# A hybrid attention/mLSTM decoder step: gates, convolution and memory rows moved into the projections beside them

**Profile.** One profiled execution on the slowest core, in us unless ns is written; L12 is line 12 of the kernel. 1 busy time (PEld: TensorE's weight loads), 2 busy tenths in 40 slices (PEclk: granted clock), 3 DMA queues, 4 the chain that ended last, 5 costly groups with the idle time before them and its releaser, 6 DMA issues.

```text
span 2256.1 us, 30064 instructions
## 1 busy us (share of the span) xinstructions
PE 1997.9 (89%) x13010; PEld 1877.3 (83%) x13010; DVE 969.0 (43%) x1668; ACT 432.5 (19%) x805; POOL 91.4 (4%) x89
## 2 busy tenths in 40 slices
PE   5998888998377697868998789899999999999997
PEld 5996658998367456768897569899999999999997
DVE  7223762246565445458224113533333433333344
ACT  2004660001321034003103320300000000000016
POOL 3000002000121020000000000000000000000000
PEclk8999999999688699889999999999999999999999
DMA  4205601110054485103303231111111111111112
GB/s 148 97 28 210 243 21 38 40 44 10 15 205 150 151 374 195 56 28 114 92 19 131 105 110 46 38 41 36 45 56 37 37 48 46 46 35 53 43 38 80
DMA packets 166005, 189.03 MB, mean 84 GB/s; under 512 B 15927, under 2 KB 153687, under 8 KB 161178
## 3 DMA queue, kind: packets, MB, share of 16 engines
q1 hardware_dynamic: 164378, 154.19, 20.9%
q10 hardware_dynamic: 1536, 33.56, 3.9%
HBM read 170.95 MB, written 50.33 MB: 98 GB/s over the span
## 4 chain that ended last, share of the span: by engine, by line
PE 49%; DVE 2%; ACT 2%; issue 1%; DMA 0%; DVEq 0%; ACTq 0%
PE psum L253 43%; PE psum L1960 2%; PE psum L1632 1%; ACT scratch L1653 1%; PE psum L1750 1%; DVE weights_lo L210 0%; DVE scratch L1690 0%; PE psum L1763 0%; DMA weights_raw<-in_w_cv_dram 0%; PE psum L1788 0%; PE psum L1621 0%; ACT wide L1812 0%; DVE weights_hi L208 0%; PE psum L1936 0%; PE psum L1581 0%
## 5 line engine op out<-in xcount | busy, mean ns | idle before, releaser
L253 PE MATMUL psum<-x_hi,weights_hi 128*128 128x384 f32 (+1 forms) x2136 | 483.1, 335 | 56.0 <-DVE x_lo L291 23.5
L253 PE MATMUL psum<-x_lo,weights_hi 128*128 128x384 f32 (+1 forms) x2328 | 521.3, 332 | 0.0
L253 PE MATMUL psum<-x_hi,weights_lo 128*128 128x384 f32 (+1 forms) x2136 | 477.5, 332 | 0.0
L208 DVE CAST weights_hi<-weights_raw 128x1024 fp32r<-128x1024 f32 (+1 forms) x138 | 92.0, 667 | 833.0 <-PE psum L253 819.4
L253 PEld LDWEIGHTS psum<-x_hi,weights_hi 128*128 128x128 f32 x2136 | 371.6, 192 | 63.0 <-issue 51.1
L253 PEld LDWEIGHTS psum<-x_lo,weights_hi 128*128 128x128 f32 x2328 | 405.2, 191 | 0.0
L253 PEld LDWEIGHTS psum<-x_hi,weights_lo 128*128 128x128 f32 x2136 | 371.2, 191 | 0.0
L210 DVE TENSOR_TENSOR weights_lo<-weights_raw,weights_hi 128x1024 fp32r<-128x1024 f32 (+1 forms) x138 | 161.7, 1172 | 4.7
L1876 ACT ACTIVATE scratch<-scratch 128x1088 f32<-128x1088 f32 x22 | 24.5, 1114 | 419.8 <-DVE scratch L1890 419.8
L253 PE MATMUL psum<-hidden_hi,weights_lo 128*128 128x384 f32 (+1 forms) x432 | 95.2, 328 | 0.0
L253 PE MATMUL psum<-hidden_hi,weights_hi 128*128 128x384 f32 (+1 forms) x432 | 95.2, 328 | 0.0
(11 more groups left out here) (341 smaller groups left out, 2423.7 us busy)
## 6 DMA issues: line engine op xcount, KB each, us to landing
weights_raw<-in_w_in_dram SPq DMA_DIRECT2D x28, 512.0 KB, 3.7
work<-in_cache_win_k_dram SPq DMA_DIRECT2D x6, 2048.0 KB, 12.9
work<-in_cache_win_v_dram ACTq DMA_DIRECT2D x6, 2048.0 KB, 13.3
weights_raw<-in_w_gate_dram SPq DMA_DIRECT2D x22, 512.0 KB, 3.8
weights_raw<-in_w_up_dram SPq DMA_DIRECT2D x22, 512.0 KB, 3.7
weights_raw<-in_w_down_dram SPq DMA_DIRECT2D x24, 384.0 KB, 3.4
weights_work<-in_cache_mem_k_dram SPq DMA_DIRECT2D x8, 1024.0 KB, 4.9
work<-in_cache_mem_v_dram SPq DMA_DIRECT2D x8, 1024.0 KB, 11.7
```

Of the source, the lines that this page charges most:

```text
L208: nc.vector.tensor_copy(whi[:, w, 0:nk, :], raw[:, w, 0:nk, :]).then_inc(w_high, 1)
L253: mm = nc.tensor.matmul(PS[:, 3 * s + c, 0:n], w[:, slot, k0 + k], x[part][:, k0 + k, t0:t0 + n], start=(k == 0 and w is whi and part == 0 ...
```

**Old kernel.**

- median of 3 runs: 2257.61 us (2256.64 to 2257.64)
- the profiled execution's own time: 2258.22 us
- its span, first to last instruction: 2256.1 us
- mean granted TensorE clock: 0.944
- busy: TensorE, VectorE, ScalarE, GpSimdE: 1997.9, 969.0, 432.5, 91.4 us

**Computes.**

```python
z = rmsnorm(x, g_mix) @ w_in                      # attention q,k,v | qk_pre | mv | mo | mi | mf
att = combine_groups(dilated attention of 8 heads)
qk  = silu(causal_conv(qk_pre, conv_w, conv_b))   # width 4, per channel
ig, lf = mi + b_ig, log_sigmoid(mf + b_fg)        # 8 heads
# mLSTM in chunks: cumulative sum of lf, running maximum, scores q k^T times exp(...), state C, n, m
ml  = sigmoid(mo + b_og) * mlstm(qk, mv, ig, lf)
h   = x + [rmsnorm(att) | rmsnorm(ml)] @ w_out
mem_k, mem_v = rmsnorm(mem) @ w_ck, rmsnorm(mem) @ w_cv   # 256 memory tokens
h   = h + CrossAttn(rmsnorm(h), mem_k, mem_v); h = h + SwiGLU(rmsnorm(h)); y = rmsnorm_final(h)
```

**Modification.**

1. ml_proj: five of the ten tables (`ml_early_loads`) are loaded behind the first two qk weights; the convolution state is turned ahead of the qk blocks; biases and softplus run before them, the scans and rows of the gates with qk blocks 0 to 3, `conv_block` with qk 4 to 7 and mv 0 to 3, the samples' convolution after mv 3, the sigmoid of mo k after its take. The samples' rows are turned on TensorE between mv and mo.
2. conv_state and conv are gone as stages. gates is one interleaved stage: v and k tiles are turned in turns into two banks each, the columns go in between, three copies take them in place of nine.
3. Scores: one matmul per head, on 64 partitions (row group 0 or 64), 128 columns; `qz` and its GpSimdE copies are gone; `head_sel` and `gu` are used on 8 partitions. Heads lie in the order even, odd (`place`).
4. Output projection: `split_at` stands behind the takes; memory tokens are loaded behind the third weight block, turned on TensorE after blocks 2 and 3, copied on VectorE in iterations 3 and 4, their highs and lows made there too. The stages out and mem_turn end without barriers.
5. Semaphores are shared (`pool_made`, `y_stored`).

```diff
+        def ml_early_loads(sp):
+            sp.wait_ge(out_stored, 16 * mark["kv"])
+            sp.wait_ge(o_ready, len(UNITS))
+                for dst, src in ((restart[0:H], A["restart"]), (b_ig), (b_fg), (state_mlstm_m), (state_conv)):
+                    sp.dma_start(dst, src).then_inc(ml_early, 16)
...
+        def mix_turn_tensor(pe):
+            def v(g):
+                if g >= 2: pe.wait_ge(ct_taken, 3 + g - 1)
+                ... 4 transposes of mv into PS[0:n, g % 2]
+            def k(g):
+                if g >= 2: pe.wait_ge(kt_taken, g - 1)
+                ... 4 transposes of qk into PS[0:n, 2 + g % 2]
+            def columns():
+                pe.wait_ge(gate_rows, ROWS_READY)
+                ... 9 transposes of rows4
+                pe.wait_ge(ml_landed, 16 * 5)
+                ... 4 matmuls pair_sel x dkrow
+            v(0); v(1); k(0); columns()
+            for g in range(1, TT):
+                k(g)
+                if g + 1 < TT: v(g + 1)
+            tails()
...
         def scores_tensor(pe, c, n):
             t0 = c * P
-            pe.wait_ge(qz_ready, 2 * c + 2)
             for p in range(NP):
-                nc.tensor.matmul(bank2(n, p // 2, 1)[:, 2 * (p % 2):2 * (p % 2) + 2], qk[:, NP + p, t0:t0 + n],
-                                 q_part(c, n)[:, 2 * p:2 * p + 2], start=True, stop=True)
+                for e in range(2):
+                    rows = slice(HD * e, HD * e + HD)
+                    nc.tensor.matmul(PS[0:n, e, p * P:p * P + n], qk[rows, NP + p, t0:t0 + n], qk[rows, p, t0:t0 + n],
+                                     start=True, stop=True, tile_position=(HD * e, 0))
...
         def out_tensor_halves(pe):
                 products(1, (xhi, xlo), NP, CHUNKS, ..., (n0 + j) % 2, 0).then_inc(z_ready, 1)
+                if j in (2, 3):
+                    mem_turn_tensor(pe, (2 * j - 4, 2 * j - 3))
...
         def out_vector_halves(dve):
             for j in range(KB):
-                split_at(dve, n0 + j + 2 if j + 2 < KB else NB["mk"] + j + 2 - KB) if j else None
                 dve.wait_ge(ml_half_ready, j + 1)
                 ...
                 nc.vector.tensor_tensor(XT[:, j], XT[:, j], out_part[:, 1], ALU.add).then_inc(z_taken, 1)
+                split_at(dve, n0 + j + 2 if j + 2 < KB else NB["mk"] + j + 2 - KB)
+                if j in (3, 4):
+                    mem_turn_vector(dve, (2 * j - 6, 2 * j - 5))
+                if j in (5, 6):
+                    for k in range(4 * j - 20, 4 * j - 16):
+                        low(dve, mem_T, mhi, mlo, k, NMEM, G_MEM, J["mem"][2])
                 if j: add_square(dve, nacc, j - 1, N, J["cross"][0])
...
+        def mem_turn_tensor(pe, groups):
             pe.wait_ge(mem_landed, 16)
+            for g in groups:
+                if g >= 2:
+                    pe.wait_ge(mem_taken, g - 1)
+                ... 4 transposes into PS[:, 6 + g % 2], then mem_turned
...
+            for j in range(2 * NP):                       # VectorE, ml_proj
+                split_at(dve, NB["qk"] + j + 2)
+                take(dve, qk, j, NB["qk"] + j, nr, None, CHUNKS)
+                if j < NP: gate_steps[j](dve)
+                else: conv_block(dve, j - NP)
+            for j in range(NP):
+                split_at(dve, NB["mv"] + j + 2)
+                take(dve, mv, j, NB["mv"] + j, nr, None, CHUNKS)
+                conv_block(dve, NP + j)
+            conv_vector(dve)
+            for j in range(NP):
+                if j + 2 < NP: split_at(dve, NB["mo"] + j + 2)
+                if j == 0: dve.wait_ge(conv_used, 2 * NP + 1)
+                if j == 2: dve.wait_ge(out_stored, 16 * mark["conv_rows"])
+                take(dve, sig_o, j, NB["mo"] + j, nr, None, CHUNKS)
```

More of the change, by code:

```diff
@@ L665, in ml_tables @@
                                  (state_rows[0:DB * 3], A["state_conv"].rearrange("b j c -> (b j) c"))):
+                    sp.dma_start(dst, src).then_inc(ml_early, 16)
+        def ml_tables(sp):
+            sp.wait_ge(phase_done, 4 * PH["ml_proj"])
+            with nc.allow_non_contiguous_dma(reason="small tables"):
+                for dst, src in ((head_sel[0:H].rearrange("p a b -> p (a b)"), A["head_sel"]),
+                                 (pair_sel[0:H].rearrange("p a b -> p (a b)"), A["pair_sel"]),
+                                 (causal, A["causal"]), (sample_causal[0:NS], A["sample_causal"]),
+                                 (batch_sel[0:NS], A["batch_sel"])):
                     sp.dma_start(dst, src).then_inc(ml_landed, 16)
@@ new lines, in gate_sums_vector, with gate_maxima_vector @@
+        def gate_sums_vector(dve):
+            chain = chains["dve"]
+            dve.wait_ge(gexp, 1)
+            chain(nc.vector.scalar_tensor_tensor(out=gf[0:H], in0=gf[0:H], scalar=0.0, in1=gm[0:H],
+                                                 op0=ALU.min, op1=ALU.subtract))
+            nc.vector.tensor_tensor_scan(gb[0:H], restart[0:H], gf[0:H], 0.0, ALU.mult, ALU.add)
+        def gate_maxima_vector(dve):
+            nc.vector.tensor_tensor_scan(gm[0:H, 0:SEQ], gf[0:H, 0:SEQ], gi[0:H, 0:SEQ], NEG, ALU.add, ALU.max)
+            for b in range(DB):
+                t = slice(SEQ + b * DT, SEQ + (b + 1) * DT)
+                last = nc.vector.tensor_tensor_scan(gm[0:H, t], gf[0:H, t], gi[0:H, t], mrow[0:H, NC + b:NC + b + 1],
+                                                    ALU.add, ALU.max)
+            chains["dve"](last)
@@ new lines, in mix_turn_scalar, with take @@
+        def mix_turn_scalar(act):
+            chain = chains["act"]
+            def take(g):
+                n = P if g != TT - 1 else NS
+                act.wait_ge(ct_turned, 3 + g + 1)
+                nc.scalar.activation(v1[0:n, g, :].rearrange("p (h d) -> p h d", h=H)[:, :, 0:HD],
+                                     PS[0:n, g % 2, :].rearrange("p (h d) -> p h d", h=H), ACT.Copy).then_inc(ct_taken, 1)
+            for g in range(6):
+                take(g)
+            act.wait_ge(cols_taken, 3)
@@ L1473, in out_loads @@
                 sp.dma_start(XT[:, j, :], XT_DRAM[:, j * N:(j + 1) * N]).then_inc(xt_back[j // 4], 16)
-            proj_load(sp, w, 8, NB["out"], start=2)
+            proj_load(sp, w, 3, NB["out"], start=2)
+            mem_load(sp)
+            proj_load(sp, w, 8, NB["out"], start=3)
         def out_tensor_halves(pe):
@@ L2363, in _ @@
                     att_squares_pool(pool)
-                elif name == "out":
+                    conv_x_pool(pool)
+                elif name == "mem_proj":
                     ml_squares_pool(pool)
```

415 lines of the change are left out of this document (198 added, 217 removed).

**Forecast.** TensorE, busy 89% of the span, was taken as the bound, gains lying where it idles. 43.3 + 6 + 23.3 + 11.3 - 1.0 = 82.9 off 2258.22 gave 2175.3, as median 2174.7 us; range 2161 to 2190.

**Effect.** Faster: a run takes 3.7% less time than it did.

The changed kernel takes **2174.7 us** (median of four runs, 2170.3 to 2176.5) against 2257.6: ratio 0.963, interval 0.9613 to 0.9646. The forecast was 2174.7. The profiled execution took 2176.5, with 2174.6 of span, 81.5 less than the span of before. That the sum came out to the tenth is luck: the terms behind it were off by up to 5 us, in both directions, as the rest of this text shows.

The account below looks back on a forecast made before the run.

Parts of the forecast that it names:

- A: From last projection matmul to first chunk: 61.7 us before, 18.4 after, a gain of 43.3 (bounds 39.5 to 45).
- M: Start of the mixed stage behind the projections; columns done at M+4.0, tables at M+4.2, decays taking 1.9 to M+6.1.
- B: Chunks and sample stage: scores on row groups 0.4 us less per chunk, first chunk 3.0; gain 6 (0 to 11).
- rival 2: Scores on row groups win nothing, by changes of form or more chunks at 1.2 GHz: 2183 us; chance 0.09.
- The 3.0 us of the first chunk: First chunk's scores and masks no longer at 1.2 GHz, as TensorE comes from turns: about 3.0 of its 10.8 us.
- C: Output projection, six blocks: 82.1 in place of 105.4 us, a new 5.4 us wait behind block 3 included; gain 23.3.
- D: Memory rows, from last output block to first take of w_ck: 27.2 us before, +16 after; gain 11.3 (9 to 13).
- Hiding: VectorE has at most 8.1 of 12.0 us per projection block with the moved work, so TensorE does not wait.
- rival 5: Slower than before, VectorE bounding the 16 projection blocks from 12.0 us of work per block: 2260 and more; chance 0.01.
- Rivals 1: Turns do not bring the clock up in the stage behind the projections: 8 us worse, 2183; chance 0.07.
- Rival 4: The stall behind block 3 of the output projection is hidden or small: 8 us better, 2167; chance 0.07.
- a loss of 1.0: Sample rows turned on TensorE between mv and mo lie on the path: 1.04 us for 8 such transposes.

Follow-up runs that it names:

- before_row_scores: The kernel before with scores on row groups and without GpSimdE's padded q, masks staying on 128 partitions: 2242.9 us, ratio 0.9941.
- before_split_moved: The kernel before with one edit: in the output projection each weight split stands behind the take of the same block's second half; 2221.1 us, ratio 0.9843.
- mem_turn_after: The changed kernel with the memory rows' turning, highs and lows all behind the output projection again, splits in their new place: 2171.3 us, ratio 0.9618.
- conv_twice: The changed kernel with the arithmetic of each conv_block on VectorE done twice with the same result: 2179.0 us, ratio 0.9652.
- full_scores: The changed kernel with the old full-width scores on zero-padded q written by GpSimdE, masks staying on 8 partitions: 2189.4 us, ratio 0.970.

**Why the prediction was right, and where it was not.**

**A, 39.9 against 43.3.** The mechanism and the handover were right (2.8 us from the last matmul to the stage, forecast 2.75; decays at M+4.4, forecast M+4.2). The step that failed is the clock: I let it be low up to M+6.1 and high behind, as if a clock only rises. In fact it began high and could fall, for 0, 3.5 or 10 us of the same code, which gives 17.6 to 21.9. The forecast of 18.4 is inside that, and the bound of 39.5 for the gain was nearly touched by the trace. The rate of 0.183 us per turn that I took for the low clock came from a stretch that had both levels; at 1.2 GHz it is 0.215, a group of four in 0.86. A second, smaller miss: the wait before v8 was 1.3, not 0.6; the load of ScalarE's table alone takes 1.28 there, and my sum had no figure for it.

**B, 1.0 against 6.** The term that was mis-sized most, and two errors lie over each other. The weight loads of the scores take 0.97 us in place of 1.59, not 1.2, so row groups are worth more than forecast; my rival reading, that a drain at each change of form eats the gain, is not borne out (cycles of 10.4 against 10.8 to 10.9 at the same clock; TensorE's weight loads are idle for 0.28 us ahead of the scores, 0.29 before the change). The drain itself is what the page "TensorEngine Tiling (Array Packing)" of the Trainium skill states in section Key Properties; it gives no length, and these rows show none that costs. But I had costed the masks on 8 partitions at nothing, and in every cycle of the ten traces with them and row groups the clock is down for a part. My rival 2 had named "more of the chunks at 1.2 GHz", but its reason, that TensorE has less to do, does not hold: before_row_scores has as little and stays at 1.00. That the masks are the cause is the suspicion of the table above, not a result. The 3.0 us of the first chunk came (10.8 to 8.0 us) and went again: the low clock met the next cycle in its place, 14.8 us against 12.5.

**C, 24.0 against 23.3, and D, 10.4 against 11.3.** The wait at L1520, the new stall of 5.4 us (5.47), its clock and the turns were all found where the prediction put them. What failed is the ledger between C and D. Of D's gain, 2.6 us come from the split's new place (27.2 became 24.6 in before_split_moved) and 1.4 more from the rest of the change, such as the missing barriers (23.2 in mem_turn_after, with the memory rows still behind). The turning itself brings 6.4 and costs 9.4 in the loop. I booked cost and gain in two terms and so did not see that this part of the change does not pay. A slip without effect: the prediction has 17.3 us per block and 1.8 of clock in it; 105.4 by six is 17.6, which leaves 2.0.

**Hiding, and rival 5.** Right: TensorE did not wait. The threshold of 12.0 us per block, only computed then, fits the two runs with 12.8 and 17.5.

**Rivals 1 and 4.** Turns do run at 2.4 GHz: in conv_twice the whole stage, 89 of whose 97 instructions are transposes, ran at 1.00, and in the kernel after the clock rose from 0.50 to 1.00 near 567.8 us, behind 5 us of nothing but transposes. The page "TensorE: Matmul & The Clock Gate" of the Trainium skill says in Part 4 that the full clock does not engage for them; the traces disagree, as the earlier trace rows did. Rival 4 is refuted by the 5.47 us.

**The unforecast rest.** 2.3 behind 952 us, 2.2 in the window stage and the first output blocks, 1.6 ahead of 553.5 where I expected a loss of 1.0. The 2.2 are 3.2 less in the window stage (112.8 to 109.6) and 1.0 more in output blocks 0 and 1 (27.5 to 28.5). In other traces of the same code the last projection matmul ends between 552.7 and 556.7, so that one row says nothing of the sample rows' cost. Against the forecast these three are 7.1 us to the good, and A and B 8.4 short: no term of the prediction earned that balance.

**What to carry to other kernels.**

Look for the instruction that waits for more than its successor needs: a split that waited for a whole block, ahead of a take that needed half of it, left TensorE idle for 3.5 us per block, and moving it was worth over a third of this change. Before work is moved under a loop, put what it costs there and what it saves outside into one line; here 9.4 against 6.4, and a shift by one block made it 1.8 against 7. A clock that may fall is a range, not a value: read the same stage in several traces before a difference of a few us is put down to an edit.

**What was not expected of the hardware.**

- The same 97 instructions of TensorE, behind the same 2.77 us pause, took 11.75, 13.4 or 16.1 us in different executions, by whether the granted clock stayed at 2.4 GHz or was at 1.2 for 3.5 or 10 us. Together with the chunks' clock that may be behind the 6 us over which runs of the changed kernel spread; only the profiled executions show a clock by stage, so it is not shown.
- The clock can fall though TensorE has been busy for 4.89 of the 5.00 us ahead: at 639 us, behind matmuls over 8 partitions (0.57 from 639.0 to 642.7, 1.00 ahead).
- Sixteen weight loads on alternate row groups took 0.97 us, 0.06 each; eight on 128 partitions took as long.
- The window stage took some 2 us longer in the three kernels where GpSimdE pads q in the chunks (before, before_split_moved, full_scores) than in the others: from its first transpose to the first output matmul 111.6 to 112.8 us against 109.2 to 110.5. GpSimdE has no such work in that stage. Why is open.
